# Turning an expert table in 32x32 squares on VectorE instead of 128x128 transposes on TensorE, with the transfers issued by SyncE

### What is the reference?

```python
q = (xt @ wq).reshape(PEER_CHUNK, PEER_HEADS, 2, PEER_HALF)
sc = jnp.einsum('thpd,hpnd->thpn', q, subkeys)
...
act = jax.nn.gelu(jnp.einsum('thkd,td->thk', u_tab[e], xt))
return jnp.einsum('thk,thkd->td', g * act, v_tab[e])
```

### What was edited?

VectorE turns each block with one instruction, which transposes squares of 32x32; PE, ACT and the two PSUM banks take no part any more. What a partition holds after it are pieces of four groups of experts, so the features of a stored row come out in another order: each of the four partition groups stores 256 features of every expert, and the rows go out in four transfers with runs of 1 KB. `h_tok` is written in the same order of features, so that the dot products stay the same. All transfers of the turning are now issued by SyncE, in one program with the refills of the weights. The blocks of v are copied as before, and the experts' stage fetches the same 8 KB rows. All calls of `rows_pe` and `rows_act` fall away; the new places of the calls, stage by stage, are below.

```diff
@@ -33,8 +33,8 @@
...
 BUFS = 9
-IN_OPENING, IN_KEYS, IN_SCORES, IN_VALUES, IN_GRAMS, IN_LEVEL, IN_CHUNKS, IN_SCAN, IN_OUT, IN_Q = 2, 2, 2, 1, 1, 2, 2, 1, 1, 1
-BLOCKS_WITH_TWO = 12
+TURN_PROJECT, TURN_OPENING, TURN_SCORES, TURN_VALUES = 3, 2, 2, 1
+TURN_GRAMS, TURN_LEVEL, TURN_CHUNKS, TURN_OUT = 1, 4, 8, 4
@@ -122,7 +122,7 @@
...
     c.rows_kept = [sem(f"rows_kept{i}") for i in range(ROWS_OUT)]
-    c.rows_full, c.rows_free = [[sem(f"rows_{n}{i}") for i in range(2)] for n in ("full", "free")]
+    c.rows_turned = sem("rows_turned")
     c.landed = [sem(f"landed{i}") for i in range(BUFS)]
@@ -247,87 +247,74 @@
...
 ROWS_IN, ROWS_OUT = 4, 3
-def in_project(n):
-    return 2 if n < BLOCKS_WITH_TWO else 1
-def rows_buffers(c, l, ctx, banks):
+SQUARE = 32
+QUADS = P // SQUARE
+def rows_buffers(c, l, ctx):
...
     r.came_in, r.turned = r.whole[:, 0:ROWS_IN, :], r.whole[:, ROWS_IN:ROWS_IN + ROWS_OUT, :]
-    r.bank = [banks.enter_context(c.nc.psum_tensor(f"rows{l}_bank{i}", [P, 512], F32)) for i in range(2)]
     r.first, r.end = l * NK, (l + 1) * NK
-    r.by_pe = r.by_act = r.first
+    r.by_dve = r.by_sp = r.first
     c.rows = r
...
-def rows_load(c, act, m):
+def rows_load(c, eng, m):
     j = m % NK
-    act.dma_start(c.rows.came_in[:, m % ROWS_IN, :], c.dram["u"][m // NK, j // 2, :, (j % 2) * D:(j % 2 + 1) * D]).then_inc(
+    eng.dma_start(c.rows.came_in[:, m % ROWS_IN, :], c.dram["u"][m // NK, j // 2, :, (j % 2) * D:(j % 2 + 1) * D]).then_inc(
         c.rows_came[m % ROWS_IN], 16)
...
-def rows_join(c, act, m):
+def rows_join(c, sp, m):
     j = m % NK
-    act.dma_start(c.uv_rows[m // 2, :, m % 2, 1, :], c.dram["v"][m // NK, j // 2, :, (j % 2) * D:(j % 2 + 1) * D]).then_inc(c.joined, 16)
-def rows_begin(c, act):
+    sp.dma_start(c.uv_rows[m // 2, :, m % 2, 1, :], c.dram["v"][m // NK, j // 2, :, (j % 2) * D:(j % 2 + 1) * D]).then_inc(c.joined, 16)
+def rows_begin(c, eng):
     for m in range(c.rows.first, c.rows.first + ROWS_IN):
-        rows_load(c, act, m)
-def rows_store(c, act, m):
-    act.wait_ge(c.rows_free[1], m + 1)
-    act.dma_start(c.uv_rows[m // 2, :, m % 2, 0, :], c.rows.turned[:, m % ROWS_OUT, :]).then_inc(
-        c.rows_kept[m % ROWS_OUT], 16)
-def rows_pe(c, pe, count):
+        rows_load(c, eng, m)
+def rows_turn(c, dve, count):
     r = c.rows
-    for m in range(r.by_pe, min(r.by_pe + count, r.end)):
-        pe.wait_ge(c.rows_came[m % ROWS_IN], 16 * (m // ROWS_IN + 1))
-        for q in range(2):
-            if m > 0:
-                pe.wait_ge(c.rows_free[q], m)
-            for k in range(4):
-                f = 4 * q + k
-                ins = c.nc.tensor.transpose(r.bank[q][:, k * P:(k + 1) * P], r.came_in[:, m % ROWS_IN, f * P:(f + 1) * P], c.ident[:, :])
-            ins.then_inc(c.rows_full[q], 1)
-    r.by_pe = min(r.by_pe + count, r.end)
-def rows_act(c, act, count):
+    for m in range(r.by_dve, min(r.by_dve + count, r.end)):
+        dve.wait_ge(c.rows_came[m % ROWS_IN], 16 * (m // ROWS_IN + 1))
+        if m >= ROWS_OUT:
+            dve.wait_ge(c.rows_kept[m % ROWS_OUT], 16 * QUADS * (m // ROWS_OUT))
+        out = r.turned[:, m % ROWS_OUT, :].rearrange("p (e k n) -> p k e n", e=QUADS, k=KD)
+        came = r.came_in[:, m % ROWS_IN, :].rearrange("p (k e n) -> p k e n", e=QUADS, k=KD)
+        c.nc.vector.transpose(out, came).then_inc(c.rows_turned, 1)
+    r.by_dve = min(r.by_dve + count, r.end)
+def rows_move(c, sp, count):
     r = c.rows
-    for m in range(r.by_act, min(r.by_act + count, r.end)):
-        if m > r.first:
-            rows_store(c, act, m - 1)
-        if m >= ROWS_OUT:
-            act.wait_ge(c.rows_kept[m % ROWS_OUT], 16 * (m // ROWS_OUT))
-        for q in range(2):
-            act.wait_ge(c.rows_full[q], m + 1)
-            c.nc.scalar.copy(r.turned[:, m % ROWS_OUT, 512 * q:512 * q + 512], r.bank[q][:, :]).then_inc(c.rows_free[q], 1)
+    for m in range(r.by_sp, min(r.by_sp + count, r.end)):
+        sp.wait_ge(c.rows_turned, m + 1)
+        turned = r.turned[:, m % ROWS_OUT, :].rearrange("p (e n) -> p e n", e=QUADS)
+        kept = c.uv_rows[m // 2, :, m % 2, 0, :].rearrange("(e i) (q n) -> q i e n", e=QUADS, q=QUADS)
+        for q in range(QUADS):
+            sp.dma_start(kept[q], turned[q * SQUARE:(q + 1) * SQUARE]).then_inc(c.rows_kept[m % ROWS_OUT], 16)
         if m + ROWS_IN < r.end:
-            rows_load(c, act, m + ROWS_IN)
-        rows_join(c, act, m)
-    r.by_act = min(r.by_act + count, r.end)
-def rows_end(c, act):
-    rows_store(c, act, c.rows.end - 1)
+            rows_load(c, sp, m + ROWS_IN)
+        rows_join(c, sp, m)
+    r.by_sp = min(r.by_sp + count, r.end)
+def rows_end(c, sp):
     for i in range(ROWS_OUT):
-        act.wait_ge(c.rows_kept[i], 16 * len(range(i, c.rows.end, ROWS_OUT)))
-    act.wait_ge(c.joined, 16 * c.rows.end)
+        sp.wait_ge(c.rows_kept[i], 16 * QUADS * len(range(i, c.rows.end, ROWS_OUT)))
+    sp.wait_ge(c.joined, 16 * c.rows.end)
@@ project
             def _(sp):
+                if l > 0:
+                    rows_begin(c, sp)
                 load_attention_tables(c, sp, l, att)
                 load_rwkv_tables(c, sp, l, rw)
-                refill(c, s, sp, l, AT_IN, N_PIN - SLOTS)
+                refill(c, s, sp, l, AT_IN, 2)
+                for m in range(N_PIN):
+                    refill(c, s, sp, l, AT_IN, N_PIN - SLOTS, m + 2, 1)
+                    rows_move(c, sp, TURN_PROJECT)
...
                         split_low(c, s, dve, AT_IN, m + 2, ws)
+                    rows_turn(c, dve, TURN_PROJECT)
...
                     weight_blocks_times_h(c, s, pe, n, at("proj", n), ws, hs)
-                    rows_pe(c, pe, in_project(n))
@@ attention
+                rows_move(c, sp, TURN_OPENING)
+                for what, t in order:
+                    rows_move(c, sp, TURN_SCORES if what == "scores" else 4 * TURN_VALUES)
...
                 ins.then_inc(S["scaled"], 1)
+                rows_turn(c, dve, TURN_OPENING)
...
+                        rows_turn(c, dve, TURN_SCORES)
...
                     for bb in range(4):
+                        rows_turn(c, dve, TURN_VALUES)
@@ rwkv
+                rows_move(c, sp, len(GT) * TURN_GRAMS)
                 for d in range(2):
+                    rows_move(c, sp, (N_LEVELS - 1) * TURN_LEVEL + TURN_CHUNKS)
...
                         operands(1)
+                    rows_turn(c, dve, TURN_GRAMS)
...
                     for lev in range(1, N_LEVELS):
+                        rows_turn(c, dve, TURN_LEVEL)
...
+                    rows_turn(c, dve, TURN_CHUNKS)
                     for g, t in GT:
@@ output
+                rows_move(c, sp, TURN_OUT)
                 for t in range(TILES):
                     sp.wait_ge(S["normed"], t + 1)
                     sp.dma_start(c.x_dram[t], x[:, t, :]).then_inc(S["stored"], 16)
+                    if t == 0:
+                        rows_move(c, sp, TURN_OUT)
...
                 for t in range(TILES):
+                    if t < TILES - 1:
+                        rows_turn(c, dve, TURN_OUT)
@@ scoring
-                refill(c, s, sp, l, AT_Q, N_PQ)
+                refill(c, s, sp, l, AT_Q, 2)
+                rows_move(c, sp, NK)
+                refill(c, s, sp, l, AT_Q, N_PQ, 2)
+                rows_end(c, sp)
...
-                        nc.scalar.copy(h_tok[:, t, 512 * h:512 * h + 512], bank[b][:, :]).then_inc(free[b], 1)
+                        nc.scalar.copy(h_tok[:, t, :].rearrange("p (q k n) -> p k q n", q=QUADS, k=KD)[:, 4 * h:4 * h + 4],
+                                       bank[b][:, :].rearrange("p (k q n) -> p k q n", k=4, q=QUADS)).then_inc(free[b], 1)
...
                 split_low(c, s, dve, AT_Q, 1, ws)
+                rows_turn(c, dve, NK)
-                rows_act(c, act, NK)
-                rows_end(c, act)
-                rows_pe(c, pe, NK)
```

More of the change, by code:

```diff
@@ L469, in _ @@
             def _(sp):
+                if l > 0:
+                    rows_begin(c, sp)
                 load_attention_tables(c, sp, l, att)
                 load_rwkv_tables(c, sp, l, rw)
-                refill(c, s, sp, l, AT_IN, N_PIN - SLOTS)
+                refill(c, s, sp, l, AT_IN, 2)
+                for m in range(N_PIN):
+                    refill(c, s, sp, l, AT_IN, N_PIN - SLOTS, m + 2, 1)
+                    rows_move(c, sp, TURN_PROJECT)
             @block.scalar
             def _(act):
-                if l > 0:
-                    rows_begin(c, act)
                 split_high(c, s, act, AT_IN, 0, ws)
@@ L484, in _ @@
                     nc.scalar.copy(pT[:, 2 * m, :], bank[b][:, 0:TOK]).then_inc(free[b], 1)
-                    rows_act(c, act, in_project(2 * m))
                     if m + 2 < N_PIN:
                         split_high(c, s, act, AT_IN, m + 2, ws, at("proj", 2 * m + 1))
-                    rows_act(c, act, in_project(2 * m + 1))
             @block.vector
@@ L531, in split_low, with refill @@
                               ALU.subtract).then_inc(s.named["w_low"], 1)
```

(30 more changed lines are left out.)

### Where does the old version spend its time?

The page is one execution under the profiler, slowest core; times in us unless marked ns, Lnnn a source line. Parts: engine busy times, 40 slices in busy tenths (PEclk is TensorE's granted clock), DMA queues, the critical chain, the costliest instruction groups (busy, mean ns, idle before and its releaser), DMA issues. The chain is left out here.

```text
span 3659.7 us, 36145 instructions
## 1 busy us (share of the span) xinstructions
PE 2720.4 (74%) x12342; PEld 1681.9 (46%) x12342; DVE 1902.7 (52%) x4344; ACT 939.2 (26%) x2400; POOL 893.4 (24%) x810
## 2 busy tenths in 40 slices
PE   4787887784777888888757778867567777777775
PEld 2685786781223333333227758867522222222222
DVE  1223755488754444445551345545886555554555
ACT  1435433331111111111123454333211111111111
POOL 0010000003444444444410100000044444444441
PEclk7897898897999999999979879988789999999998
DMA  8998799787999999999979979996599999999995
GB/s 352 364 370 324 263 359 342 273 308 324 420 420 416 419 417 418 419 410 419 420 280 404 343 272 322 336 372 254 190 415 420 419 420 415 418 418 415 420 418 244
DMA packets 249735, 1340.75 MB, mean 366 GB/s; under 512 B 31178, under 2 KB 33738, under 8 KB 139218
## 3 DMA queue, kind: packets, MB, share of 16 engines
q0 software_dynamic: 110592, 805.36, 53.3%
q10 hardware_dynamic: 112192, 409.09, 30.3%
q1 hardware_dynamic: 26772, 123.99, 8.8%
HBM read 1195.69 MB, written 276.86 MB: 402 GB/s over the span
## 5 line engine op out<-in xcount | busy, mean ns | idle before, releaser
L1875 PE MATMUL acc<-exp_uv,exp_diag 128*128 128x512 f32 x3072 | 1437.8, 614 | 552.8 <-ACT exp_diag L1844 552.7
L1744 DVE CUSTOM_DVE_ANT_0 exp_uv<-exp_uv,h_tok 128x1024 f32<-128x1024 f32 x768 | 940.5, 1226 | 906.9 <-DMA exp_uv<-uv_rows,exp_eid 904.7
L1711 POOL DMA_INDIRECT exp_uv<-uv_rows,exp_eid x768 | 854.9, 1113 | 2088.9 <-PE acc L1875 1092.6
L1875 PEld LDWEIGHTS acc<-exp_uv,exp_diag 128*128 128x128 f32 x3072 | 569.0, 194 | 1409.6 <-issue 1409.0
L1853 ACT ACTIVATE exp_gel<-exp_dot 128x2 f32<-128x2 f32 x384 | 78.0, 203 | 1622.8 <-DVE exp_dot L1744 1622.8
L318 ACT COPY rows<-rows_bank 128x512 f32<-128x512 f32 x512 | 276.8, 589 | 453.8 <-PE rows_bank L303 274.4
L303 PE MATMUL rows_bank<-ident,rows 128*128 128x128 f32 x2048 | 296.5, 292 | 100.4 <-ACT rows L318 94.6
L303 PEld LDWEIGHTS rows_bank<-ident,rows 128*128 128x128 f32 x2048 | 247.2, 150 | 140.8 <-issue 135.1
L1844 ACT ACTIVATE exp_diag<-ident,exp_w 128x128 f32<-128x128 f32 x768 | 259.9, 385 | 0.3 <-issue 0.2
L567 PE MATMUL project_bank<-project_hs,project_ws 128*128 128x384 f32 x960 | 189.4, 355 | 23.6 <-DVE project_hs L555 23.6
L567 PEld LDWEIGHTS project_bank<-project_hs,project_ws 128*128 128x128 f32 x960 | 177.7, 201 | 24.4 <-DVE project_hs L555 24.4
(11 more groups left out here) (295 smaller groups left out, 2483.8 us busy)
## 6 DMA issues: line engine op xcount, KB each, us to landing
rows<-in_u ACTq DMA_DIRECT2D x256, 512.0 KB, 8.4
uv_rows<-in_v ACTq DMA_DIRECT2D x256, 512.0 KB, 9.2
uv_rows<-rows ACTq DMA_DIRECT2D x256, 512.0 KB, 8.3
ring<-in_w_ada SPq DMA_DIRECT2D x48, 1024.0 KB, 8.9
ring<-in_w_in SPq DMA_DIRECT2D x20, 1024.0 KB, 8.7
ring<-in_wq SPq DMA_DIRECT2D x16, 1024.0 KB, 8.1
exp_uv<-uv_rows,exp_eid POOLq DMA_INDIRECT x768, 11.5
ring<-in_w_out SPq DMA_DIRECT2D x8, 1024.0 KB, 13.6
```

Source lines behind the costliest of these rows:

```text
L1711: nc.gpsimd.indirect_dma_start(buffer_of(n)[:, :], None, uv_rows, bass.IndirectOffsetOnAxis(eid[:, t, k:k + 1], 0)).then_inc(c.landed[land ...
L1744: V.tensor_tensor_reduce(buffer_of(n)[:, 0:D], buffer_of(n)[:, 0:D], h_tok[:, t, :], 1.0, 0.0, ALU.mult, ALU.add, dot[:, j % 8, n % G:n % ...
L1875: ins = nc.tensor.matmul(acc[2 * t + h][:, :], diag[:, n % DIAGS, :], buffer_of(n)[:, D + 512 * h:D + 512 * h + 512], start=(k == 0), stop ...
```

### How long did it take before?

| | us |
|---|---|
| median of 3 runs | 3663.37 |
| lowest and highest | 3656.47, 3664.37 |
| span of the profiled execution | 3659.7 |
| busy: PE, VectorE, ACT, GpSimd | 2720.4, 1902.7, 939.2, 893.4 |

### Did it help?

The edit cost 4.4% of the run time.

The kernel became slower: 3823.94 us (median of 4 runs, 3821.93 to 3826.46) against 3663.87 before (median of 4 as well), a ratio of 1.0445 with a 95% interval of 1.0432 to 1.0458. That is 160 us, about 80 per layer. The profiled execution spans 3824.5 us.

What follows compares the result with a forecast made beforehand. DMA was taken as the floor: 65 of its 84 idle us per layer back, minus about 33 for short runs, gives 32 per layer, 64 in both, so 3600 us against 3663.87 before; range 3490 to 3735, chance 0.63 for faster.

Steps and rivals of the forecast that it cites:

- DMA is the floor: In each layer's turning stretch, the transfers remain, so at most DMA's idle 84 us per layer can be had.
- 65 of its 84 idle us per layer will come back: In each layer's turning stretch, 65 us of the 84 us of idle DMA time were expected back.
- Short runs cost 33 us per layer: Stores in 1 KB packets: about a third of up to 100 us per layer, so about 33 us lost.
- a line through the queues' means: Packet times of 0.28 us (8 KB) and 0.16 us (4 KB), extended to 0.07 us for 1 KB: 0.8 us more per store.
- A turn costs VectorE 1.23 us: Each of 256 VectorE passes over 128x1024 costs 1226 ns, as in the experts' stage: 157 us per layer.
- Taking the turns from TensorE and ACT is worth up to 196 us per layer: Transposes and PE's eviction waits removed: up to 148 + 48 = 196 us per layer if PE alone set the pace.
- The way to the other side: Short runs cost 100 us per layer, losing some 35 net, about 3735 us; VectorE's level-chain waits add; slower had chance 0.29.
- the upper bound of the range: The slow end of the forecast for the whole kernel's time, 3735 us.

### Why was the prediction wrong?

The main cause of the 160 us is the placing. The rwkv stage inverts matrices in two chains of five levels, and the change put four blocks into each level instead of two (62 instead of 52 in the whole stage, and 8 instead of 16 in scoring). Each block means three transfers of 512 KB, and in these levels, with DMA full, a block took 4.05 us; so a level lasted 16.2 us, where the kernel before had needed 10.36 us for a level with two blocks. With the old number of blocks in each level, at the keys, at the scan and in scoring, and all else of the change kept, the kernel took 3694.65 instead of 3823.94 us. With the changed numbers in the old kernel, TensorE and ACT turning, that one rose from 3663.86 to 3797.94 us. The second cause is the short runs: with one store of 4 KB runs per block the changed kernel took 3784.2 us. That kernel leaves out the ordering of the features, so its rows mix several experts; it times the stores and is no replacement. Both edits together gave 3660.09 us, against 3663.86 for the kernel before on the same chip, so these two causes account for the loss.

- *DMA is the floor, and 65 of its 84 idle us per layer will come back.* This is the step that failed: the 65 us of idle DMA per layer that were to come back were given no reason, and instead idle DMA grew by 64, from 84 to 148 us (share 0.81 over 781 us). The idle time was an average over 700 us, and a floor over a whole stretch is reached only if the transfers are spread so that every part can hide its share of them. The change bunched them: DMA was full in the levels (share 1.04) while VectorE waited in them, and nearly empty in the scan (0.03) and at the end of scoring (0.00), where no turns were left. What had to be counted was blocks per place times the time of a block: four times 4.05, or 16.2 us, in a level that had taken 10.36. Over the ten levels that difference is 58 us, most of the 87 us by which the stage grew. A count over the whole stage would not have shown it: 62 blocks at 4.1 us are 254 us, just the 254.0 us that the stage took before.
- *Short runs cost 33 us per layer, a third of what a line through the queues' means gives.* About right as queue time, too much at the end. By the queue's shares its time rose by some 29 us per layer, 0.23 us per block instead of the line's 0.8, and the kernel became 40 us shorter in both layers together, 20 in each, when the runs were long again. The line came from two queues whose packets differ in more than their size: one fetches rows by index, the other loads, stores and copies blocks. The Trainium skill, Perfetto Trace Analysis, section DMA Optimizations, says that transfers under 2 KB carry a significant overhead each. The case here is a near one, since each store is of 128 KB and only its packets have 1 KB; these packets in place of those of 4 KB cost 40 us of 3824.
- *A turn costs VectorE 1.23 us.* Right: 1238 ns.
- *Taking the turns from TensorE and ACT is worth up to 196 us per layer if PE sets the pace.* PE did not set the pace of the whole. With both costs of the change edited away, PE is busy for 455 instead of 555 us in the turning of layer 1, and the kernel takes the time that it took before. Some parts did gain: project became 30 us shorter, attention 16, and each chain of levels took 41.5 instead of 50.9 us. Others lost nearly as much: the step from project to attention grew by 21 us, the part of rwkv ahead of the chains by 8, and the products behind each chain, where eight turns in a row wait for stores, by 7. DMA's share stays at 0.89 beside 0.88, which fits a pace set by the transfers, but a run with less to transfer was not made. The granted clock fell as well, from 0.89 to 0.79 in this stretch, and what that took back was not measured apart.
- *The way to the other side: short runs at their full cost, with VectorE's waits in the level chain to add to it.* The direction was there, its terms the wrong way round: the waits in the chain were the large part, the runs the small one, and together they passed the upper bound of the range. The diff showed the change from two to four turns per level, and the prediction did not use it.

### What carries over to other kernels?

When background transfers are fed from fixed places in an engine's program, count for each place (here a level of a chain, or a run of products) the transfers put there times the time of one with DMA full, and compare that with the place's own work. An average DMA share over several stages says nothing of it, and here a count over the whole stage did not either. A change that moves such work to another engine should keep the counts per place, so that the engine is judged and not the placing. Freeing a busy engine can shorten the parts that it paced and still bring nothing in all, as here, where the next part then waited for transfers.

### What did the runs show of the hardware?

With PE idle between the levels, its granted clock fell to a mean of 0.72 over the rwkv stage of the changed kernel, beside 0.94 before, so part of the stage ran at the lower of the two levels, 1.2 GHz. The same products right behind the levels (count, then min/median/max in ns), in the kernel before, in the changed one, in the changed one with the old placing and long runs, and in the old kernel with four blocks per level:

```profile
L1322 PE MATMUL rwkv_bank<-rwkv_A_tok,rwkv_DT x48: 222/275/275, 2268.4 to 2382.6; 128*128 128x64 f32 x48
```

```profile
L1304 PE MATMUL rwkv_bank<-rwkv_A_tok,rwkv_DT x48: 421/421/447, 2378.1 to 2536.8; 128*128 128x64 f32 x48
```

```profile
L1310 PE MATMUL rwkv_bank<-rwkv_A_tok,rwkv_DT x48: 275/275/294, 2250.6 to 2368.1; 128*128 128x64 f32 x48
```

```profile
L1322 PE MATMUL rwkv_bank<-rwkv_A_tok,rwkv_DT x48: 314/421/421, 2368.4 to 2520.7; 128*128 128x64 f32 x48
```

So behind the levels the clock fell with the number of blocks per level, whichever engine turned them, and not with the loss of the transposes: without any transpose the products took 275 ns as long as the levels held two blocks, and with the transposes they took 421 ns once the levels held four. Over the whole stage both count: the mean granted clock was 0.89 in the old kernel with four blocks per level, 0.80 in the changed one with the old placing and long runs, and 0.72 in the changed one. What the clock is worth in time was not measured apart; with the old placing and long runs, the changed kernel's rwkv stage was still 13 us longer than before. Unexpected was also how much the loads matter: three buffers for loads and four for stores, instead of four and three, cost 64 us.
